# Hybrid attention encoder in fp32: token-wise opening with fused norms, norm rows spread by a matmul, earlier weights and residuals at the hand-overs, query transposes in four banks

### What is the reference?

```python
def layer_norm(x, g, b):
    mu = jnp.mean(x, axis=-1, keepdims=True)
    var = jnp.mean(jnp.square(x - mu), axis=-1, keepdims=True)
    return (x - mu) * lax.rsqrt(var + LN_EPS) * g + b

def encoder_layer(x, ...):
    h = x @ w_in                                   # 1024 -> 2912
    (a_q, a_k, a_v, a_g, b_cq, b_ckv, b_kr, b_g, c_q, c_k, c_v, c_g) = jnp.split(h, split_at, axis=-1)
    oa = window_attn(a_q, a_k, a_v, sink, t5_table) * silu(a_g)
    ob = mla(b_cq, b_ckv, b_kr, w_uq, q_norm_g, kv_norm_g, w_uk, w_uv) * silu(b_g)
    oc = neighborhood_attn(c_q, c_k, c_v, rpb) * silu(c_g)
    o = jnp.concatenate([oa, ob, oc], axis=-1) @ w_out
    return layer_norm(DEEPNORM_ALPHA * x + o, ln_g, ln_b)

def trunk(x, ...):
    x = layer_norm(x, ln_in_g, ln_in_b)
    for l in range(2):
        x = encoder_layer(x, ...)
    return x
```

### What was edited?

For pass 0 the order of the units starts with the token-wise unit tc (one tile of 128 tokens at a time), and its products for tile 0 need only that tile's x; the transposes of tiles 2 and 3 stand between its products. The norm of these four tiles is fused into two VectorE operations for a tile (subtract the mean and multiply by the gain; multiply by the reciprocal deviation and add the bias). Gain and bias are loaded as one row each, spread over the partitions by four matmuls with a row of ones, and copied by ScalarE. The last pass uses the same fused norm, the last tile in two halves, each with a store of its own. The left half of each tile's statistics is taken ahead of its last output unit. The query transposes of B use four banks, each query tile is waited for at its first score, and the query projection waits for its own part of the latent alone. At the hand-overs residual tiles are loaded earlier, one low part of the next first weights moves from GpSimd to VectorE, and the low part of the second unit stands ahead of the bias rows on GpSimd. The diff is cut to this.

```diff
+def in_units(s):
+    return IN_UNITS if s else ("tc",) + tuple(u for u in IN_UNITS if u != "tc")
...
+def after_rms(s, u):
+    return u == ("tc" if s else "ag0")
...
+        gb_row, one_row = hflat[0:1, 0:2 * DM], hflat[0:1, 2 * DM:2 * DM + P]
...
-                        uses.take(("bqT", s, t), 6 + t % 2)
+                        uses.take(("bqT", s, t), 4 + t % 4)
...
-                    pe.wait_ge(lat_done, lat_no[s, t])
+                    pe.wait_ge(lat_q_done, lat_no[s, t])
...
+            pe.wait_ge(lat_done, lat_no[s, NT - 1])
...
-            for key in [("bqT", s, NT - 2), ("bqT", s, NT - 1)] + [("bk", s, B_HEADS - 1, SEQ_LEN[s] // 512 - 1)] + \
+            for key in [("bk", s, B_HEADS - 1, SEQ_LEN[s] // 512 - 1)] + \
                     [("bv", s, t) for t in range(NT - 4, NT)]:
                 wait_read(pe, key)
...
                     _, qt, h = u
+                    if h == 0:
+                        wait_read(pe, ("bqT", s, qt))
...
+                    pe.wait_ge(pre_row, 16 * 2)
+                    pe.wait_ge(pre_mem, 3)
+                    for n in range(4):
+                        nc.tensor.matmul(bank[n], one_row, gb_row[:, 512 * n:512 * n + 512], start=True, stop=True).then_inc(pre_wide, 1)
                     pe.wait_ge(ident_loaded, 16)
-                    x_tiles(s, x_at_start(s))
-                    pe.wait_ge(pre_const, 16 * 5)
-                    nc.tensor.matmul(bank[3][0:A_HEADS, :], t5_sb, onehot, start=True, stop=True).then_inc(pre_mm, 1)
+                    x_tiles(s, range(2))
+                def x_of_tile(t):
+                    if t >= 2:
+                        x_tiles(s, (t,))
+                    for hf in range(2):
+                        wait_read(pe, ("xT", s, t, hf))
...
-                for i, u in enumerate(IN_UNITS):
+                for i, u in enumerate(in_units(s)):
                     for hf in range(2):
                         pe.wait_ge(w_split[hf], split_no[s, u])
                     if s == 0 and i == 1:
+                        pe.wait_ge(pre_const, 16 * 5)
+                        wait_read(pe, ("xT", s, NT - 1, 1))
+                        nc.tensor.matmul(bank[7][0:A_HEADS, :], t5_sb, onehot, start=True, stop=True).then_inc(pre_mm, 1)
+                    if s == 0 and i == 2:
                         pe.wait_ge(pre_neg, 1)
-                    if u in TOKEN_UNITS:
+                    if s == 0 and i == 0:
+                        pe.wait_ge(pre_gb, 2)
+                        in_token(s, i, u, x_of_tile)
+                    elif u in TOKEN_UNITS:
                         in_token(s, i, u)
                     else:
                         in_feature(s, i, u, {"ck": rest_of_x, "cg": first_scores}.get(u))
...
+            for n, row in enumerate((ln_in_g, ln_in_b)):
+                act.dma_start(gb_row[:, DM * n:DM * n + DM], row.unsqueeze(0)).then_inc(pre_row, 16)
+            act.dma_start(_all(ident), c_ident).then_inc(ident_loaded, 16)
+            act.wait_ge(pre_mem, 3)
+            nc.scalar.activation(ln_sd[:, 11:12], eps[:, 0:1], ACT.Sqrt, bias=eps[:, 0:1])
...
             for s, NT in enumerate(NTILES):
                 if s == 0:
+                    norm_sqrt(pre_ln, 0)
+                    for n, wide in enumerate((pre_g, pre_b)):
+                        act.wait_ge(pre_wide, 2 * n + 2)
+                        nc.scalar.activation(wide.rearrange("p (b n) -> p b n", b=2), psum[:, 2 * n:2 * n + 2, :],
+                                             ACT.Copy).then_inc(pre_gb, 1)
+                    norm_sqrt(pre_ln, 1)
+                    high_part(s, 0)
                     split_high(s, 0)
+                    high_part(s, 1)
+                    norm_sqrt(pre_ln, 2)
+                    high_part(s, 2)
+                    norm_sqrt(pre_ln, 3)
+                    split_high(s, 1)
+                    high_part(s, 3)
+                    for t in range(NT):
+                        act.dma_start(y_out[0][0, q_tile(t), :], pre_bufs[t]).then_inc(pre_yp, 16)
                 else:
                     norm_last_rows(s - 1)
...
+                                nc.scalar.activation(cqT0[:, q_tile(t)], ps[:, 0:P], ACT.Copy, scale=gq0[:, 0:1])
+                                nc.scalar.activation(cqT1[0:64, q_tile(t)], ps[0:64, P:2 * P], ACT.Copy,
+                                                     scale=gq1[0:64, 0:1]).then_inc(lat_q_done, 1)
                                 nc.scalar.activation(kB_hi[NOPE:BD, :, q_tile(t)],
                                                      ps[NOPE:BD, 3 * P:4 * P].unsqueeze(1).broadcast_to([ROPE, 4, P]),
                                                      ACT.Copy).then_inc(b_hi_done, 1)
-                                nc.scalar.activation(cqT0[:, q_tile(t)], ps[:, 0:P], ACT.Copy, scale=gq0[:, 0:1])
-                                nc.scalar.activation(cqT1[0:64, q_tile(t)], ps[0:64, P:2 * P], ACT.Copy, scale=gq1[0:64, 0:1])
...
+            def left_stats(buf, k):
+                nc.vector.bn_stats(ln_st[:, k % 2, 0:6], buf[:, 0:512])
             def norm_stats(sems, buf, k):
                 st = ln_st[:, k % 2, :]
-                nc.vector.bn_stats(st[:, 0:6], buf[:, 0:512])
                 link(nc.vector.bn_stats(st[:, 6:12], buf[:, 512:1024]))
                 nc.vector.bn_aggr(ln_mv[:, k % 12, :], st).then_inc(sems[0], 1)
...
+            def prompt_stats(n):
+                dve.wait_ge(pre_x[n], 16)
+                left_stats(pre_bufs[n], n)
+                norm_stats(pre_ln, pre_bufs[n], n)
+            def scaled_rows(sems, out_sem, buf, n, k, parts, g, b):
+                dve.wait_ge(sems[1], k + 1)
+                nc.vector.reciprocal(ln_rs[:, n:n + 1], ln_sd[:, n:n + 1]).then_inc(sems[2], 1)
+                dve.wait_ge(sems[2], k + 1)
+                for cols in parts:
+                    link(nc.vector.scalar_tensor_tensor(out=buf[:, cols], in0=buf[:, cols], scalar=ln_mv[:, n, 0:1], in1=g[:, cols],
+                                                        op0=ALU.subtract, op1=ALU.mult))
+                    nc.vector.scalar_tensor_tensor(out=buf[:, cols], in0=buf[:, cols], scalar=ln_rs[:, n:n + 1], in1=b[:, cols],
+                                                   op0=ALU.mult, op1=ALU.add).then_inc(out_sem, 1)
             def prompt_norm(n):
-                if n < NTILES[0]:
-                    dve.wait_ge(pre_x[n], 16)
-                    norm_stats(pre_ln, pre_bufs[n], n)
-                if n:
-                    norm_coef(pre_ln, n - 1)
-                if n == 1:
-                    dve.wait_ge(pre_gb, 16 * 2)
-                if n:
-                    norm_gain(pre_ln[3], pre_gain, pre_bufs[n - 1], n - 1, pre_g)
-            for n in range(NTILES[0] + 1):
-                prompt_norm(n)
+                if n == 0:
+                    dve.wait_ge(pre_gb, 2)
+                scaled_rows(pre_ln, pre_ln[4], pre_bufs[n], n, n, [slice(0, DM)], pre_g, pre_b)
...
-            def norm_tail(s):
+            def tail_gain(s, back):
                 k, t = ln_no[s, NTILES[s] - 1] - 1, NTILES[s] - 1
-                norm_coef((ln_stat, ln_sqrt, ln_coef), k)
-                for back in (2, 1, 0):
-                    norm_gain(ln_norm, ln_gain, z_place(t - back), k - back, qkC[:, 0, :])
+                norm_gain(ln_norm, ln_gain, z_place(t - back), k - back, qkC[:, 0, :])
+            def last_rows(t, parts):
+                k = ln_no[RUNS - 1, t] - 1
+                scaled_rows((ln_stat, ln_sqrt, ln_coef), ln_last, z_place(t), k % 12, k, parts, qkC[:, 0, :], qkC[:, 1, :])
             for s, NT in enumerate(NTILES):
+                    prompt_stats(0)
+                    prompt_norm(0)
+                    for t in range(1, NT):
+                        prompt_stats(t)
+                        low_part(s, t - 1)
+                        prompt_norm(t)
+                    low_part(s, NT - 1)
+                else:
+                    norm_coef((ln_stat, ln_sqrt, ln_coef), ln_no[s - 1, NTILES[s - 1] - 1] - 1)
+                    tail_gain(s - 1, 2)
+                    tail_gain(s - 1, 1)
+                    if not x_at_start(s):
+                        split_low(dve, s, 1, 1)
+                    tail_gain(s - 1, 0)
+                    for t in x_at_start(s):
+                        low_part(s, t)
+                    if x_at_start(s):
+                        split_low(dve, s, 1, 1)
+                for i, u in enumerate(in_units(s)):
                     if i:
                         split_low(dve, s, i + 1, 1)
                     if s == 0 and i < 10:
...
-                    if (n, t) == (0, 2):
+                    if (n, t) == (0, 0):
                         split_low(dve, s, NU - 3, 1)
                     if n == 0:
                         dve.wait_ge(z_loaded[t], loads_of(t, 0, s))
+                    if n == 3:
+                        for m in (0, 1):
+                            wait_read(dve, ("out", s, m, t))
```

(157 more changed lines are left out.)

53 lines of the change are left out of this document (21 added, 32 removed).

### What did one profiled run look like?

One profiled execution on the slowest core, in us unless ns is written; L12 is line 12 of the kernel. 1 busy time (PEld: TensorE's weight loads), 2 busy tenths in 40 slices (PEclk: granted clock), 3 DMA queues, 4 the chain that ended last, 5 costly groups with the idle time before them and its releaser, 6 DMA issues.

```text
span 1909.2 us, 32194 instructions
## 1 busy us (share of the span) xinstructions
PE 1819.3 (95%) x12530; PEld 1478.7 (77%) x12530; DVE 936.8 (49%) x2055; ACT 786.3 (41%) x1675; POOL 469.6 (25%) x683
## 2 busy tenths in 40 slices
PE   5999999999999999999989999999999999989996
PEld 3897579889886665889979865888898766578896
DVE  4466656211425765554553476551133277655626
ACT  3445644211225665552232365331212366644512
POOL 3453403211121262001252232141111225500113
PEclk9999999999999998999999999999999999999998
DMA  6865143311125020005155350631212052000312
GB/s 206 247 219 149 36 156 89 96 47 45 45 66 142 16 73 1 1 11 190 45 155 190 98 134 23 210 100 34 67 45 67 25 142 63 24 1 2 113 43 88
DMA packets 148164, 167.16 MB, mean 88 GB/s; under 512 B 18304, under 2 KB 134400, under 8 KB 147504
## 3 DMA queue, kind: packets, MB, share of 16 engines
q1 hardware_dynamic: 146080, 158.75, 27.7%
q0 software_dynamic: 1152, 4.19, 0.5%
q10 hardware_dynamic: 784, 2.16, 0.3%
HBM read 143.00 MB, written 32.65 MB: 92 GB/s over the span
## 4 chain that ended last, share of the span: by engine, by line
PE 88%; DVE 7%; ACT 2%; issue 1%; POOL 1%; DMA 1%; SPq 0%; DVEq 0%; ACTq 0%
PE psum L612 64%; PE psum L733 8%; PE psum L703 8%; PE psum L685 6%; DVE nmax L1090 2%; PE psum L744 1%; DVE pt_sb L1114 1%; PE psum L622 1%; DVE qB_lo L1252 1%; DMA qA<-x_prompt 1%; POOL gT L1321 0%; DVE gT L1045 0%; DVE x_lo L1081 0%; ACT qB_hi L986 0%; PE psum L598 0%
## 5 line engine op out<-in xcount | busy, mean ns | idle before, releaser
L612 PE MATMUL psum<-w_hi,x_hi 128*128 128x256 f32 (+1 forms) x1344 | 380.0, 283 | 8.9 <-DVE x_lo L1275 6.7
L612 PE MATMUL psum<-w_hi,x_lo 128*128 128x256 f32 (+1 forms) x1344 | 379.7, 283 | 0.0
L612 PE MATMUL psum<-w_lo,x_hi 128*128 128x256 f32 (+1 forms) x1344 | 378.7, 282 | 0.0
L612 PE MATMUL psum<-x_hi,w_hi 128*128 128x512 f32 x816 | 327.0, 401 | 14.5 <-DVE x_lo L1081 5.8
L503 POOL TENSOR_TENSOR w_lo<-w_stage,w_hi 128x1024 fp32r<-128x1024 f32 (+1 forms) x83 | 167.1, 2024 | 696.3 <-ACT w_hi L890 696.2
L612 PE MATMUL psum<-x_lo,w_hi 128*128 128x512 f32 x816 | 325.7, 399 | 0.0
L612 PE MATMUL psum<-x_hi,w_lo 128*128 128x512 f32 x816 | 325.5, 399 | 0.0
L503 DVE TENSOR_TENSOR w_lo<-w_stage,w_hi 128x1024 fp32r<-128x1024 f32 (+1 forms) x77 | 134.7, 1766 | 327.0 <-ACT w_hi L890 327.0
L612 PEld LDWEIGHTS psum<-w_hi,x_hi 128*128 128x128 f32 x1344 | 256.0, 190 | 10.2 <-issue 10.1
L612 PEld LDWEIGHTS psum<-w_lo,x_hi 128*128 128x128 f32 x1344 | 255.5, 190 | 0.2
L612 PEld LDWEIGHTS psum<-w_hi,x_lo 128*128 128x128 f32 x1344 | 254.4, 189 | 0.0
(11 more groups left out here) (141 smaller groups left out, 2674.7 us busy)
## 6 DMA issues: line engine op xcount, KB each, us to landing
w_stage<-w_in SPq DMA_DIRECT2D x48, 512.0 KB, 4.5
w_stage<-w_in SPq DMA_DIRECT2D x88, 256.0 KB, 3.7
toep<-rpb_tile SPq DMA_DIRECT2D x12, 1152.0 KB, 15.4
rpb_tile<-rpb_col SPq DMA_DIRECT2D x48, 192.0 KB
hT<-y SPq DMA_DIRECT2D x18, 512.0 KB, 10.9
y<-hT SPq DMA_DIRECT2D x18, 512.0 KB, 2.7
w_stage<-w_out SPq DMA_DIRECT2D x32, 256.0 KB, 4.1
w_stage<-w_out SPq DMA_DIRECT2D x16, 512.0 KB, 5.1
```

What stands on the lines that cost most here:

```text
L612: last = nc.tensor.matmul(out, w, x, start=(n == 0 and part != 1), stop=(n == len(pairs) - 1 and part != 0))
```

### How long did it take before?

| | |
|---|---|
| median of 3 runs | 1909.51 us (1907.99 to 1910.28) |
| the profiled execution | 1910.99 us, span 1909.2 us |
| TensorE matmuls (PE) | 1819.3 us busy, 95% of the span |
| weight loads (PEld) | 1478.7 us |
| VectorE (DVE) | 936.8 us, 49% |
| ScalarE (ACT) | 786.3 us, 41% |
| GpSimd (POOL) | 469.6 us, 25% |
| mean granted TensorE clock | 0.987 |
| chain that ended last, share by engine | PE 88%, DVE 7%, ACT 2%, issue 1%, POOL 1%, DMA 1% |

### Did it help?

Change in run time: -1.3%.

| | before | after |
|---|---|---|
| median | 1909.89 us (1907.99 to 1911.24) | 1886.45 us (1884.54 to 1889.52) |
| ratio | | 0.9873, 95% interval 0.986 to 0.9885 |
| span of the profiled execution | 1909.2 us | 1884.9 us |
| mean granted TensorE clock | 0.987 | 0.992 |

The change takes off 23.4 us, 1.3%, and the interval of the ratio lies clear of 1. The page's first part for the kernel after: TensorE's busy time falls by only 5.9 us (1819.3 before), so most of the gain is waiting.

The account below looks back on a forecast made before the run. The prediction took TensorE to set the time almost everywhere, so only ending a wait of it, or of the opening and the end, counts. Its terms 2 + 8 + 4 + 5 = 19 us gave about 1890 us, between 1880 and 1899.

Parts of the forecast that it names:

- the opening: Start of pass 0: first product near 24 us, token-wise unit ending near 43 us instead of 45, 2 us gained.
- the query transposes: Query transposes before the first scores: four banks and a wait for one tile take 8 of 13.6 us of waits.
- the hand-overs: Between passes: the 4.3 us wait for GpSimd's low part goes, as the split precedes the bias rows; 4 us counted.
- the end: After the last residual add: half the statistics and shorter passes, about 6.9 us in all, 5 us gained.
- this chain: Token-wise opening, norm, transpose, split and product in series per tile: if the unit ends past 70 us, about 1917 us.

### Why the total was right while its terms were not

The forecast was 1890 us, made of 2 us from the opening, 8 from the query transposes, 4 from the hand-overs and 5 from the end. The time was 1886.45 us, but the term for the transposes was three times too small, the opening had the wrong sign and the hand-overs gave nothing. The errors nearly cancelled: that the total came out right is luck.

**The main cause is the query part of branch B's opening, forecast at 8 us.** Put into the kernel before by itself it made 1910.53 us into 1886.18, as much as the whole change. In the kernel before, two banks held the transposed queries, so TensorE waited 0.9 to 1.1 us after every second tile for ScalarE's high part and VectorE's subtraction, then 1.45 us for the last tile ahead of the first score. The forecast took VectorE's subtraction for each tile to stay in TensorE's path. It does not: with four banks the transposes run ahead, and with a wait for each query tile the scores of tile 0 start while VectorE works on the later tiles. The waits for it, 13.6 us in all before, are 1.0 us after. The stretch up to the first B score became 3.4 us shorter in a 4-tile pass and 5.6 us in an 8-tile pass, 18.0 us in all: 8.8 from the banks between the transposes, 5.7 at the first score, 3.5 from the latent products, which no longer wait for the key's copies. Four banks put alone into the kernel before took off only 10.9 us (1899.67 us), since the last tile's wait stayed, at 1.7 to 1.9 us a pass. The forecast left the latent wait out (3.0 us in the list of waits).

**A second effect, probably of the same cause, is the clock.** In the profiled execution before, TensorE's granted clock was at half of its 2.4 GHz for 6.8, 10.2 and 3.4 us in the B phases (the stretch from the first B score to the first output product) of three passes, right behind these short waits, and products took 0.63 us there instead of 0.39; the fourth pass had the same waits and no such stretch. In the profiled execution after no B phase had one. The forecast had no term for the clock. The Trainium skill, "TensorE: Matmul & The Clock Gate", section "A second HAM failure mode: psum-queue depth-cycling", describes a kernel that cycles through PSUM banks, leaves TensorE briefly idle between groups of products, and sees its clock alternate between half and full; the trace agrees for three of the four passes. The B phases shortened by 5.8 us, although the waits for ScalarE's exponential grew from 1.8 to 4.9 us in all. That the waits bring the clock down is argued from their order in time, not shown by a run of its own, and what the clock is worth on average stays open: with the query part alone two B phases had 3.4 us at half clock each, behind a 1.3 us wait for ScalarE that the changed kernel has too without half clock, and the B phases gained 2.6 us.

**The opening, forecast to gain 2 us, cost 8.7 us.** With the old opening put back into the changed kernel it took 1877.76 us instead of 1886.45. The traces before and after show only 5.7 us of this up to the first A score, since the old opening itself ran slower in the kernel before: that score comes at 158.96 us there and at 155.52 with the old opening in the changed kernel. The first product does come earlier (25.52 us against 32.17), close to the forecast 24, but the token-wise unit ends at 47.35 us, where 43 was forecast: the failed step is the length of the chain behind the first product. Tile by tile the chain of norm, transpose, split and product is serial: TensorE waits 1.67, 1.52 and 1.66 us inside the unit, the clock is at half for 3.4 us from the last of these waits on, and transposes of two tiles (1.04 and 1.09 us) and the bias table's product (1.02 us), which stood ahead of the first product, now stand behind it. The forecast had named this chain as what could make the change slower, but only for a unit that ends past 70 us. It also took 1.23 us for every norm pass; two of the eight took 3.24 and 3.29 us, each while GpSimd ran its two weight subtractions. The Trainium skill, "SBUF — State Buffer", section "Who interferes with whom", says that a VectorE instruction with two SBUF inputs contends with a GpSimd instruction that reads SBUF; the trace agrees, 1.28 us alone and 3.24 us beside it, although a pass over which GpSimd's first subtraction began still took 1.28. A later part of the loss is a 2.23 us wait at 71 us, with 3.4 us at half clock behind it, after a weight load that was queued after the bias table's copies, which ScalarE now issues at 60 us instead of 40.

**The hand-overs, forecast at 4 us, gave nothing.** From the first output product of a pass to the first A score of the next, the three took 854.6 us before and 854.9 after. The wait for GpSimd's low part (4.34 us, between the second and the third pass) did go, but a wait of 4.70 us appeared one unit later: the stores of the last rows, which wait for GpSimd's bias rows, stand in the DMA queue ahead of the third unit's weights. With those stores one unit later this wait vanished, the stretch from the last output product to the next first A score shortened by 8.6 us and the kernel took 1880.86 us, though the intervals of the two times overlap. The step that failed is the assumption that a wait is gone when the instruction that ended it is moved: the bias rows that were let pass behind the split still held the queue. At the two hand-overs into the 8-tile passes the wait for the last x tile's low part grew from 2.88 to 4.86 us. VectorE now waits 2.51 us for the high part of the next weights and takes 2.64 us for their low part ahead of it; that this is the cause is read from the trace, no run took it away. The forecast had counted this move as costing about what it saves.

**The end, forecast at 5 us, gave 4.9.** From the last product to the end 16.40 us became 11.48. The passes behind the last residual add took 7.2 us where 6.9 was forecast. Two deviations that the forecast left out nearly cancel: the add itself starts 1.8 us behind the last product instead of 0.5, as VectorE is still at the passes of the tile before, and only 2.5 us instead of 4.2 follow VectorE's last pass, which now has half a tile to store. No run has the new end alone.

### What carries over to other kernels?

When TensorE waits for the readers of a bank, price the whole stage that the wait paces, its clock included, and not the sum of the waits; and let the first consumer wait for its own tile, since more banks alone only move part of the wait to it. An earlier first product need not be a gain: compare when the same work is finished. After moving the instruction that ends a wait, follow what it displaced through every queue that waits for it, the DMA queue too, up to the next unit.

### What was not expected of the hardware?

In the kernel before, short waits of about 1 us each were in three of four passes followed by stretches at half clock, as long as 10.2 us in the second pass, behind three waits of 1.06, 0.90 and 0.90 us and one of 1.45. A fused fp32 norm pass on VectorE with two operands in SBUF took 2.5 times as long (3.24 us against 1.28) while GpSimd subtracted weights, whose two subtractions took 6.62 us where one took 2.40 us elsewhere in the same run.
